# Refilling the slots of the first row half as whole chunks in a streamed mixture of experts

### What is the reference?

```python
D_MODEL = 1024
EXPERT_FF = D_MODEL // 2
N_EXPERTS = 32
...
def hier_moe(h, w_group, b_group, w_expert, b_expert, w_in, w_out):
    ...
    def expert_block(args):
        xb, e = args
        hu = xb @ w_in[e]
        return (jax.nn.silu(hu[:, :EXPERT_FF]) * hu[:, EXPERT_FF:]) @ w_out[e]

    y_buf = lax.map(expert_block, (x_buf, block_expert)).reshape(cap, d)
    y = y_buf[dest] * flat_w[order][:, None].astype(y_buf.dtype)
    out = jnp.zeros_like(ht).at[token_of].add(y)
    return out.reshape(bsz, seqlen, d)
```

### Which lines change?

The four chunks are loaded whole, by the ordinary path, each after the signal that the first row half is done. The early quarter loads, their two semaphores, the signal after the first row block and the wait of TensorE for the early parts go away. The matmuls and their order stay.

```diff
-            def freed(r, it):
-                return is_int(it, 0) and RING + EXTRAS <= r < RING + EXTRAS + GRP
...
             def experts(layer):
-                def load_freed(r0):
-                    for part, ks in ((0, slice(0, 1)), (1, slice(1, KD // 2))):
-                        if part:
-                            sp.wait_ge(*expert_read(layer, 0, 0))
-                        else:
-                            sp.wait_ge(first_k_done, layer + 1)
-                        for r in range(r0, r0 + GRP):
-                            c = ring_chunk(layer, r, 0)
-
-                            def copy(dst, src):
-                                sp.dma_start(dst[:, ks, :], src[:, ks, :])\
-                                  .then_inc(loaded[c % RING] if part else first_part_in, 16)
-
-                            expert_chunk(layer, r % QC // GRP, GRP * (r // QC) + r % GRP, copy, chunk(c))
-
                 def load_next(r, it):
-                    if freed(r, it):
-                        if r == RING + EXTRAS:
-                            load_freed(r)
-                        return
                     expert_chunk(layer, r % QC // GRP, it * (GRP * UN) + (GRP * (r // QC) + r % GRP),
                                  lambda dst, src: load_expert(layer, r, dst, src, it), home(layer, r, it))
...
                                 else:
-                                    if freed(r + x, it):
-                                        pe.wait_ge(first_part_in, 16 * GRP * (layer + 1))
                                     arrived(ring_chunk(layer, r + x, it), it)
...
                                     i = up(group(r), 0, 0, gate_up, [k])
-                                if k == 0:
-                                    i.then_inc(first_k_done, 1)
                             i.then_inc(rows_done, 1)
```

More of the change, by code:

```diff
@@ L194, in build @@
         first_pick, first_rows = sem("first_quad_tile0_picked"), sem("first_quad_half_gathered")
-        first_k_done, first_part_in = sem("first_row_block_done"), sem("first_freed_parts_in")
         asg_ready, pos_done, nblk_ready = sem("assigned"), sem("positions_done"), sem("blocks_ready")
```

### What does the profiler show before the change?

One profiled execution on the slowest core, in us unless ns is written; L12 is line 12 of the kernel. 1 busy time (PEld: TensorE's weight loads), 2 busy tenths in 40 slices (PEclk: granted clock), 3 DMA queues, 4 the chain that ended last, 5 costly groups with the idle time before them and its releaser, 6 DMA issues.

```text
span 1224.5 us, 11888 instructions
## 1 busy us (share of the span) xinstructions
PE 890.7 (73%) x5014; PEld 415.0 (34%) x5014; DVE 273.2 (22%) x454; ACT 128.2 (10%) x313; POOL 21.1 (2%) x27
## 2 busy tenths in 40 slices
PE   7999998847474756566589999886647474747566
PEld 5865655222221212121134455532122221312112
DVE  3438723220202020202041241422020202020203
ACT  1011201000000001000010141110000000101000
POOL 1000100000000000000001000000000000000000
PEclk9999997977777868787889999898787787878787
DMA  9795346999999999999999524699999999999997
GB/s 342 210 315 225 138 188 257 416 425 427 428 427 428 428 428 428 429 428 428 418 409 415 225 85 190 240 415 429 428 429 428 428 428 428 428 428 427 427 420 291
DMA packets 50623, 447.20 MB, mean 365 GB/s; under 512 B 4624, under 2 KB 6968, under 8 KB 26000
## 3 DMA queue, kind: packets, MB, share of 16 engines
q1 hardware_dynamic: 49600, 443.90, 87.5%
q0 software_dynamic: 976, 2.63, 1.4%
HBM read 443.88 MB, written 2.62 MB: 365 GB/s over the span
## 4 chain that ended last, share of the span: by engine, by line
PE 46%; DMA 45%; SPq 4%; DVE 3%; issue 1%; ACT 1%; POOL 0%; DVEq 0%
PE ps L1100 45%; DMA ring<-in_moe_w_in 28%; DMA ring<-in_moe_w_out 17%; SPq L404 2%; SPq L317 2%; PE ps L1103 1%; DVE work L985 1%; DMA xs<-const_turned 0%; DVE work L913 0%; DVE work L992 0%; DVE work L727 0%; DVE work L997 0%; DVE work L987 0%; DVE xs L715 0%; DVE xs L1038 0%
## 5 line engine op out<-in xcount | busy, mean ns | idle before, releaser
L1100 PE MATMUL ps<-ring,work 128*32 128x512 f32 (+1 forms) x3456 | 626.9, 706 | 260.4 <-DMA ring<-in_moe_w_in 177.4
L1100 PEld LDWEIGHTS ps<-ring,work 128*32 128x32 f32 (+1 forms) x3456 | 199.1, 138 | 639.2 <-issue 633.4
L1100 PE MATMUL ps<-work 128*128 128x128 f32 (+4 forms) x978 | 184.5, 365 | 7.9 <-DVE work L971 4.3
L983 DVE TENSOR_SCALAR work<-work 128x512 f32<-128x512 f32 x16 | 6.8, 427 | 694.9 <-ACT work L609 694.9
L1100 PEld LDWEIGHTS ps<-work 128*128 128x128 f32 (+2 forms) x978 | 128.5, 198 | 74.6 <-issue 60.0
L1103 PE MATMUL ps<-first,work 128*128 128x128 f32 x176 | 29.5, 320 | 57.5 <-DVE work L992 49.5
L557 ACT ACTIVATE work<-ps,first 128x128 f32<-128x128 f32 x120 | 34.2, 368 | 276.5 <-PE ps L1100 276.5
L1100 PE MATMUL ps<-work,ring 128*128 128x256 f32 x256 | 57.6, 388 | 1.3 <-issue 1.3
L985 DVE RECIPROCAL work<-work 128x512 f32<-128x512 f32 x16 | 53.6, 3353 | 0.6
L614 ACT COPY work<-ps 128x512 f32<-128x512 f32 x32 | 18.7, 585 | 333.3 <-PE ps L1100 333.3
L1100 PEld LDWEIGHTS ps<-work,ring 128*128 128x128 f32 x256 | 49.9, 196 | 9.3 <-issue 2.3
(11 more groups left out here) (114 smaller groups left out, 247.0 us busy)
## 6 DMA issues: line engine op xcount, KB each, us to landing
ring<-in_moe_w_in SPq DMA_DIRECT2D x116, 2048.0 KB, 19.8
ring<-in_moe_w_out SPq DMA_DIRECT2D x48, 2048.0 KB, 22.9
ring<-in_moe_w_out SPq DMA_DIRECT2D x36, 512.0 KB, 14.0
ring<-in_moe_w_in SPq DMA_DIRECT2D x16, 1024.0 KB, 19.9
ring<-in_hg_w_in SPq DMA_DIRECT2D x7, 2048.0 KB, 21.4
work<-in_moe_w_out SPq DMA_DIRECT2D x4, 2048.0 KB, 9.8
ring<-in_w_kv SPq DMA_DIRECT2D x4, 2048.0 KB, 23.2
ring<-in_moe_w_out SPq DMA_DIRECT2D x4, 1536.0 KB, 10.9
```

The costliest lines, as they stand in the source:

```text
L1100: return pe.matmul(o, l, r, start=start, stop=stop)
```

### What were the times without the change?

| what | value |
|---|---|
| time, median of 3 runs | 1228.64 us (1227.52 to 1228.66) |
| profiled execution, its own time | 1226.31 us |
| its span | 1224.5 us |
| TensorE busy with matmuls | 890.7 us (73%) |
| TensorE weight loads | 415.0 us (34%) |
| VectorE busy | 273.2 us (22%) |
| ScalarE busy | 128.2 us (10%) |
| bytes moved by DMA | 447.20 MB, mean 365 GB/s |
| chain that ended last | PE 46%, DMA 45%, SyncE's queue 4%, VectorE 3% |

### What was predicted before the run?

Transfers set the pace of the expert stages: 5.15 us of later start less 1.2 and 0.6 us of bridged dips leaves 3.35 us a layer, 6.7 us for two, so 1235.3 us, range 1232.0 to 1239.0.

### Did it help?

The kernel needs nearly the same time, 0.35% more.

The change makes the kernel a little slower: 1232.18 us (median of 8 runs, 1228.0 to 1234.04) against 1227.7 us for the kernel before, run beside it (median of 8, 1224.64 to 1229.12). The ratio is 1.0035 with a 95% interval of 1.0019 to 1.005, that is 2.3 to 6.1 us of 1227.7. Forecast was 6.7 us.

A forecast was written before the change was run, and what follows sets the result against it.

The forecast's parts named there:

- the holes of the two-part load: Low rates at 206 to 212 us (1.2 us) and 220 to 230 us (0.6 us), which whole chunks should bridge.
- One reading: Expert stages: from the seventh slice on the core moves 415 to 429 GB/s in nearly every slice.
- the price of the later start: Head of each expert stage: all four chunks go out 5.15 us later than the early quarters, in both layers.
- The rival that the forecast named: Next loads gated by PE's slots until some 244 us, room for late 2 MB: 1228.6 us; no change, chance 0.08.
- the first reader of a refilled slot: The down projection at about 224 us in layer 0 still has time in hand after the later load.

The follow-up runs named there:

- four quarters: Kernel before, but each slot loaded in four quarters, each issued when its row block is done; 1225.07 us against 1227.13, ratio 0.9986.
- two halves: Kernel before, but the early part is half a slot, issued when the second row block is done; 1224.92 us against 1227.13, ratio 0.9976.

### Why was the prediction right in kind and too large?

The forecast said that transfers set the end of the expert stages, that taking away the early quarter loads starts the refill 5.15 us later in each layer, that 1.8 us of it come back because the holes of the two-part load close, and that 6.7 us in all remain. The direction and the mechanism hold; the size was 4.5 us (2.3 to 6.1), and 6.7 lies above that. (One reading was off by a slice, without weight: the rate of 415 GB/s and more begins in the eighth slice, the seventh has 257.)

**Main cause of the slowdown.** With the refill issued when the whole first row half is done, the DMA queue stands empty for 5.0 us more in each layer, and the transfers that follow run no faster than those of the kernel before (425 to 430 GB/s, and 406 to 423 in the last 50 us, in both), so the bytes not moved in that time are never made up. Counted at 428 GB/s over the first 404.7 us of an expert stage, from the first matmul of its first row half (M), the changed kernel has lost 10.05 us of transfer a layer and the kernel before 7.17: 2.9 us a layer, in two traces of each. Two runs confirm it from both sides. With the two parts kept but both issued late the kernel took 1233.02 us, 1.0042 of the kernel before: the moment of the start does it, not the code that went away nor, in the main, the size of the pieces. With the whole chunks held back another 7.2 us it took 1245.79 us, 6.8 us a layer on top of the changed kernel, nearly all of the delay.

**The two holes were sized rightly.** The forecast had 1.2 us for the low rates behind the early quarters and 0.6 us for the dip before the next slots come free. In the loss counted along the stage they are 1.3 us (6.06 less 4.80) and 0.6 us (400 to 410 GB/s over 10 us) in the kernel before, and in the changed kernel both are gone. The first one's cause is that 2 MB run out before the rest is issued: with both parts issued together the rate at that place was 449 GB/s in place of 347, and with halves in place of a quarter and three quarters 432.

**The step that failed is the price of the later start, put at the full 5.15 us; it measured 4.56 us.** The forecast took for granted that an empty queue starts alike with small and with large loads. It does not. Counted from the first matmul of the row half, the kernel before issues its first load at 2.7 us and has lost 4.80 us of transfer when it runs at full rate; the changed one issues at 7.7 us and has lost 9.36 (means of two layers and two traces). So the issue came 5.0 us later and not 5.15, the start itself cost 2.1 us before and 1.7 us after, and the price of the later start is 9.36 - 4.80 = 4.56 us. These 0.6 us a layer take the forecast from 6.7 to 5.5 us, near the 5.8 us that two times 2.9 us give.

**Between these 5.8 us and the 4.5 us of the medians the cause stays open; the difference is within the interval.** It is not that a byte late at the head was made up on the way. The matmuls on the last weights of layer 1 began as many microseconds behind M as the transfers had lost, plus 425.8 and 427.5 us in the two traces of the kernel before, 425.7 and 425.6 after, 425.6 with both parts late, 425.7 with the chunks held back longer, 425.6 with four quarters and 425.3 with two halves; in layer 0 it is plus 428.0 to 428.8 us in all eight. So losses from 6.5 to 17 us came out at the end to within 0.8 us, with one exception, the second trace of the kernel before, whose last weights came some 1.8 us later than its loss says, which narrows the difference between the two kernels in those traces.

What else differs between the spans goes with TensorE's granted clock and not with the moment of the refill. In five traces the last 16 matmuls on weights of layer 0 ran at a granted clock of 0.53 to 0.59, and the last 24 matmuls took 6.9 to 7.2 us; there the way from layer 0's experts to the next M took 144.31 us. In the other three the clock was 1.00, the 24 took 5.6 us and the way 144.70 to 144.75 us. The kernel with both parts late is in the second group, beside the kernel before, and those with four quarters and two halves are in the first, beside the changed one. The two together make both traces of the changed kernel some 1.1 us longer. The router's 16 matmuls show it on the way, at a granted clock of 0.80 before and 1.00 after (layer 1; start us, us, what, and what they waited for):

```profile
772.89 2.37 PE L1100 MATMUL ps<-late,work 128*128 128x36 f32 x16 [0.20 <-DVE work L727]
```

```profile
776.21 1.98 PE L1077 MATMUL ps<-late,work 128*128 128x36 f32 x16 [0.20 <-DVE work L704]
```

**The rival that the forecast named**, that slots freed by TensorE leave the queue room for late bytes, falls: with 7.2 us more of delay it would have left the time alone, and the time rose by 13.6 us. The forecast was also right that the first reader of a refilled slot has time in hand: the first quad's down projection does not wait for its weights in the trace of after. The second quad's first row half does now end a transfer on the chain of waits and starts 41.5 us behind M, where it started 40.5 us behind it before; the loss in transfers grows alike in both kernels from there on (0.7 us from M + 33.7 to M + 404.7), so that wait adds nothing to it.

The Trainium skill, Perfetto Trace Analysis, section DMA Optimizations, says that splitting DMAs may let some of them start sooner, and that the task may complete sooner where the DMA engines are generally idle. The traces agree in part: in this stage the engines were idle at the head alone (a DMA share of 0.03 just before the changed kernel's refill, 1.01 over the 8 us from 211.04 us on), and the early start that the split allowed is worth the 4.5 us that the change gives up. The same section's first advice, that larger DMA sizes use the bandwidth better, agrees with the run with both parts late: with the start as late as with whole chunks it lost 10.94 us of transfer a layer where they lost 10.05. That page has transfers under 2 KB in mind, which no run here compares.

### What carries over to other kernels?

Where a stage streams weights at full rate to its end, its time is decided by when the queue first fills and by every hole in it. Count bytes from a fixed event at the head in both traces: the difference says what a change at the head costs, here 5.8 us, to hold against the 4.5 us (2.3 to 6.1) of the medians. An early partial load is worth its lead less the hole behind it, so size it to last until the rest can be issued: here halves issued 1.9 us later lost no more transfer time (7.37 against 7.17 us a layer) than the early quarter, and that kernel was not slower, at 1224.92 us against 1227.13. Price the start of an empty queue with the sizes at hand, and don't assume that it costs the same for small and large loads. Before calling a difference between two traces an effect of the change, look at more traces: one late landing or one stretch at a lower clock is as large.

### What did the runs show of the hardware?

Between the first issue and the full rate an empty queue lost 1.7 us of transfer time with whole 2 MB chunks and 2.1 us with 0.5 MB quarters; with both parts issued back to back it was about 1.9 us (9.71 less 7.8). After that, pieces of 0.5 and 1.5 MB first moved at the full rate (449 GB/s over 4 us), then somewhat below it (416 and 399 GB/s over the next 8 us in layers 0 and 1, where whole chunks had 432 and 436).

The tail of a stage is less sure than its head: the loss in transfers up to 404.7 us repeats within 0.3 us, while the last weights of layer 1 came 1.7 us apart in two executions of one kernel. The last 24 matmuls of a layer took 5.57 us in some traces and up to 7.2 us in others: the first 16 of them 1.92 us at a granted clock of 1.00 (2.4 GHz), and 3.1 to 3.6 us at 0.53 to 0.60 (mostly 1.2 GHz).

Left open is why the kernel with two halves is faster than the kernel before, by a ratio of 0.9976 (0.9964 to 0.9989), though the head loses as many bytes. In its trace the last weights of layer 1 came 432.13 us behind M, 0.6 and 2.2 us earlier than in the two traces of the kernel before, and the way from layer 0's experts to the next M took 144.31 us; no run isolates either. It doesn't stand alone: against the kernel before, all five kernels came out 1.0 to 2.6 us below what their transfers say (4.5 for 5.8 us with the change, 5.9 for 7.5 with both parts late, 18.7 for 19.6 with the chunks held back, -2.1 for -0.2 with four quarters, -2.2 for 0.4 with halves; in three of the five the difference is within the interval). That suggests something in the kernel before, whose last weights came late in one trace of two, rather than what each run changed. How often they come late isn't shown.
